# Issuing both score pieces of an attention unit together, and moving 21 more key and query tiles into the attention

**Profile.** How to read it: one execution, slowest core, us unless ns; L and a number is a source line. 1 busy time by engine, 2 the same in 40 slices (tenths; PEclk the granted TensorE clock), 3 DMA queues, 4 the chain that set the end, 5 groups by cost and what they waited for, 6 DMA issues and landing times.

```text
span 815.8 us, 16332 instructions; the slowest of 8 cores (811.2 to 815.8 us)
## 1 busy us (share of the span) xinstructions
PE 779.4 (96%) x5900; PEld 407.5 (50%) x5900; DVE 377.9 (46%) x834; ACT 439.6 (54%) x796; POOL 129.8 (16%) x157
## 2 busy tenths in 40 slices
PE   5899999999999999999999999999799999999996
PEld 2454555446555565655555565655344444444442
DVE  3656555513553735537355553646522222222344
ACT  2444454377677687776876687677122222222433
POOL 1100000100000100001000100001133333322564
PEclk9999999999999999999999999999999999999999
DMA  8974330260001010000100101001472222220596
GB/s 193 244 201 129 104 114 24 45 112 2 1 2 28 2 24 5 2 14 15 27 2 2 27 2 27 2 1 28 69 165 38 39 39 39 39 40 1 185 299 238
DMA packets 18560, 52.42 MB, mean 64 GB/s; under 512 B 2705, under 2 KB 3089, under 8 KB 18226
## 3 DMA queue, kind: packets, MB, share of 16 engines
q0 software_dynamic: 7776, 16.78, 13.4%
q1 hardware_dynamic: 10562, 34.34, 12.9%
q10 hardware_dynamic: 144, 0.26, 0.1%
HBM read 59.76 MB, written 8.39 MB: 84 GB/s over the span
## 4 chain that ended last, share of the span: by engine, by line
PE 92%; DVE 3%; DMA 2%; issue 1%; ACT 1%; DVEq 0%; POOL 0%; ACTq 0%; POOLq 0%
PE psum L935 15%; PE psum L970 15%; PE psum L998 14%; PE psum L918 10%; PE psum L873 10%; PE psum L867 7%; PE psum L1030 7%; PE psum L1013 7%; PE psum L953 4%; PE psum L855 2%; DMA arena<-w_wide 2%; PE psum L965 1%; DVE arena L1302 0%; ACT arena L1087 0%; DVE arena L1306 0%
## 5 line engine op out<-in xcount | busy, mean ns | idle before, releaser
L1072 ACT ACTIVATE arena<-psum 128x256 bf16<-128x256 f32 (+2 forms) x504 | 283.6, 643 | 95.0 <-PE psum L935 68.2
L935 PE MATMUL psum<-arena 128*128 128x130 bf16 x2176 | 152.8, 220 | 1.8 <-DVE arena L1306 1.0
L935 PEld LDWEIGHTS psum<-arena 128*128 128x128 bf16 x2176 | 128.4, 98 | 32.9 <-issue 22.5
L970 PE MATMUL psum<-arena 128*128 128x512 bf16 x512 | 140.4, 385 | 4.2 <-DVE arena L1228 2.2
L998 PE MATMUL psum<-arena 128*128 128x512 bf16 x512 | 118.1, 385 | 0.0
L918 PE MATMUL psum<-arena 64*128 64x512 bf16 (+3 forms) x640 | 108.6, 353 | 5.6 <-ACT arena L1072 4.8
L1102 ACT ACTIVATE arena<-psum,arena 128x512 f32<-128x512 f32 x64 | 44.0, 687 | 126.9 <-PE psum L998 126.9
L1361 DVE SCALAR_TENSOR_TENSOR arena<-arena,psum 128x512 f32<-128x512 f32 x64 | 44.0, 687 | 124.8 <-PE psum L1013 124.8
L873 PE MATMUL psum<-arena 128*128 128x512 bf16 x384 | 89.8, 379 | 0.0
L998 PEld LDWEIGHTS psum<-arena 128*128 128x128 bf16 x512 | 50.6, 99 | 62.0 <-issue 4.2
L867 PE MATMUL psum<-arena 128*128 128x512 bf16 x256 | 64.0, 394 | 6.3 <-DVE arena L1162 5.5
(11 more groups left out here) (91 smaller groups left out, 632.6 us busy)
## 6 DMA issues: line engine op xcount, KB each, us to landing
arena<-x_perm SPq DMA_DIRECT2D x48, 512.0 KB, 5.4
arena<-w_chunk POOLq DMA_DIRECT2D x40, 256.0 KB, 5.2
out_own<-arena SPq DMA_DIRECT2D x15, 512.0 KB, 4.1
arena<-w_y POOLq DMA_DIRECT2D x8, 256.0 KB, 6.2
arena<-wo_r POOLq DMA_DIRECT2D x1, 2048.0 KB, 20.0
arena<-w_wide POOLq DMA_DIRECT2D x4, 256.0 KB, 10.6
arena<-w_wide POOLq DMA_DIRECT2D x1, 1024.0 KB, 13.8
arena<-gpost SPq DMA_DIRECT2D x1, 512.0 KB, 6.3
```

What stands on the lines that cost most here:

```text
L935: mm = engine.matmul(acc, lhsT=PT[n % NPT][:, 2 * kd + m, cb * 128:(cb + 1) * 128], rhs=V[:, kd * 16 + j, h, :], start=(opened.get(bk) != ...
L970: mm = engine.matmul(bank(bk), lhsT=ring[w % NR][:, k, :], rhs=hTo[:, k, t * 512:(t + 1) * 512], start=(k == 0), stop=(k == KC - 1))
L1072: ins = engine.activation(out=PT[n % NPT][:, a0:a1, c0 * 128:c1 * 128], in_=psum[:, a0:a1, c0 * 128:c1 * 128], func=AF.Exp, bias=bias, sca ...
```

**Old kernel.**

| | us |
|---|---|
| three runs | 883.53, 817.62, 817.65 |
| median | 817.65 |
| profiled execution, its own time | 817.37 |
| span of its slowest core (core 4) | 815.8 |
| spans of the other cores | 811.2 to 815.3 |
| busy: TensorE, ScalarE, VectorE, GpSimd | 779.4, 439.6, 377.9, 129.8 |
| share of TensorE in the chain that ended last | 92% |

**Reference program.**

```python
def hybrid_layer(x, layer_idx, w_in, ..., g_pre, g_post):
    h = rms_norm(x, g_pre)
    proj = h @ w_in
    q, k, v, z_a, cb, cc, cx, z_c, ga, gc = jnp.split(proj, idx, axis=-1)
    lam = (jnp.exp(jnp.sum(lambda_q1 * lambda_k1)) - jnp.exp(jnp.sum(lambda_q2 * lambda_k2)) + lam_init)
    ...
    o = diff_attention(q, k, v, lam, alibi_slopes(ATTN_HEADS))   # softmax map 0 - lam * softmax map 1, causal, ALiBi
    o = rms_norm(o, subln_gain) * (1.0 - lam_init)
    y_attn = (o.reshape(B, S, ATTN_WIDTH) * jax.nn.silu(z_a)) @ w_attn_o
    u = causal_depthwise_conv(cc * cx, conv_w)
    y_conv = ((cb * u) * jax.nn.silu(z_c)) @ w_conv_o
    b_a, b_c = jnp.split(b_merge, 2)
    y = jax.nn.sigmoid(ga + b_a) * y_attn + jax.nn.sigmoid(gc + b_c) * y_conv
    out = y @ w_out
    return x + rms_norm(out, g_post)
```

**Patch.** A unit's first piece waits for the exponentials of both pieces of the unit before, so that both pieces follow one another on TensorE, each with its own signal to ScalarE. The list of late key and query tiles grows from 6 to 27 (of 48): heads 1 to 3 keep the queries, the keys of own blocks, and one key tile for the attention. The weights of heads 2 and 3 for them come through the ring of weight buffers, ahead of the other ring weights, so ring numbers shift by 4. A late query tile is waited for only by scores of its own query range. Once all exponentials are dealt, side tiles may also use banks 0 to 3. The order of side tiles, some costs of `deal()`, its bound BACKLOG and the buffers for tanh of z (own ones now) change with it.

```diff
-KQ_FIRST = True
-BACKLOG = 3.5
+BACKLOG = 3
+WHOLE_OF = (1, 1)
+KQ_QUOTA = 0.85
+def whole(n):
+    return n % WHOLE_OF[1] < WHOLE_OF[0]
 def key_query_steps():
-        quota += 0.0 if n < 4 else 1.0 if kd == 1 else 2.0
+        quota += 0.0 if n < 4 else KQ_QUOTA
...
-            waiting += [("k", kd, i // 4, h) for h in range(4)]
-            if kd == 1:
-                waiting += [("q", 0, i // 4, h) for h in range(4)]
-    return steps, waiting
+            t = i // 4
+            if kd == 0:
+                waiting.append(("k", 0, t, 0))
+            else:
+                waiting += [("k", 1, t, h) for h in range(4) if t < 3 or h == 0] + [("q", 0, t, 0)]
+    return steps
+def late_tiles():
+    out = []
+    for h in range(1, 4):
+        out += [("k", 1, 3, h)] + [("k", 0, t, h) for t in range(4)] + [("q", 0, t, h) for t in S_ORDER]
+    return out
+KQ_RING = {("k", 2): 0, ("q", 2): 1, ("k", 3): 2, ("q", 3): 3}
+CONV_W = 4
+MERGE_W = 20
...
 def deal():
-        if kq and KQ_FIRST:
-            return kq[0]
...
+        if kq:
+            w = KQ_RING.get((kq[0][1], kq[0][4]))
+            return kq[0] if w is None or end["w", w] <= now else None
...
+                if p == PIECES_OF[n][0] and len(PIECES_OF[n]) == 2 and p and whole(n):
+                    prior.append(("exp", p - 1))
-                late = [x for x in KQ_LATE if x[3] == h]
+                late = [x for x in KQ_LATE if x[3] == h and (x[0] == "k" or x[2] == s)]
+            if len(bank_free) == 1 and nx["exp"] == len(PIECES):
+                bank_free.update({b: end["exp", len(PIECES) - 1] for b in range(4)})
...
-                did("pe", pick, len(kds) * (0.04 + 0.0535 * ncols(n)))
+                mode = 0.0 if order["pe"] and order["pe"][-1][0] == "qk" else 0.21
+                did("pe", pick, mode + len(kds) * 0.0535 * ncols(n))
...
+                    banks.append(min(bank_free, key=lambda b: (bank_free[b], -b)))
...
             def side_step(i, k):
-                bk = 7
-                if k == 0 and i:
-                    pe.wait_ge(s_out, i)
+                bk = SIDE_BANK[i]
+                if k == 0:
+                    earlier = [j for j in range(i) if SIDE_BANK[j] == bk]
+                    if earlier:
+                        pe.wait_ge(s_out, earlier[-1] + 1)
+                    elif bk < 4:
+                        pe.wait_ge(s_prob, len(PIECES))
```

More of the change, by code:

```diff
@@ L123, in key_query_steps @@
         if kd == 2:
-            waiting.sort(key=lambda x: (x[3], x[0] != "q"))
-            while waiting[0][3] == 0:
-                steps[n].append(waiting.pop(0))
+            steps[n] += waiting
         elif i % 4 == 3:
-            waiting += [("k", kd, i // 4, h) for h in range(4)]
-            if kd == 1:
-                waiting += [("q", 0, i // 4, h) for h in range(4)]
-    return steps, waiting
-KQ_STEPS, KQ_LATE = key_query_steps()
+            t = i // 4
[9 more added lines that the diff above has]
+    return out
+KQ_STEPS, KQ_LATE = key_query_steps(), late_tiles()
 KQ_EARLY = [x for step in KQ_STEPS for x in step]
+KQ_RING = {("k", 2): 0, ("q", 2): 1, ("k", 3): 2, ("q", 3): 3}
+CONV_W = 4
+MERGE_W = 20
 SIDE_STEPS = {"kq": 8, "z": 8, "halo": 2, "cc": 8, "cx": 8, "cb": 8, "zc": 8, "tr": 1}
@@ L172, in deal @@
     cur = None
-    bank_free = 0.0
+    bank_free = {7: 0.0}
+    banks = []
     total_side = sum(SIDE_STEPS[x[0]] * SIDE_MM[x[0]] for x in kq + conv) + NG * (1.83 + 0.23)
@@ L181, in deal @@
     wneed = {"cc": 0, "cx": 1, "cb": 2, "zc": 3}
-    for w in range(6):
-        end["w", w] = -20.0
-    nx["w"] = 6
+    for w in range(NR):
+        end["w", w] = 7.0 + w
+    end["wz"] = 6.0
     def av_of_unit(n):
@@ L197, in side_pick @@
         z = nx["z"]
-        if z < NG and (z <= g + Z_AHEAD) and (z < NZ or ("gate", z - NZ, 3) in end):
+        if z < NG and (z <= g + Z_AHEAD) and (z < NZ or ("gate", z - NZ, 3) in end) and now >= end["wz"]:
             return ("z", z)
+        if kq:
+            w = KQ_RING.get((kq[0][1], kq[0][4]))
+            return kq[0] if w is None or end["w", w] <= now else None
         if nx["conv"] < len(conv):
@@ L204, in side_pick @@
                     return None
-                ws = (4 * x[1], 4 * x[1] + 1)
+                ws = (CONV_W + 4 * x[1], CONV_W + 4 * x[1] + 1)
             else:
-                ws = (4 * x[1] + wneed[x[0]],)
+                ws = (CONV_W + 4 * x[1] + wneed[x[0]],)
             t = when(*[("w", w) for w in ws])
@@ L249, in deal @@
                     cands.append((t, 1.5, ("avm", avm[0])))
-            x = None
+            if len(bank_free) == 1 and nx["exp"] == len(PIECES):
+                bank_free.update({b: end["exp", len(PIECES) - 1] for b in range(4)})
             if cur is not None:
                 cands.append((0.0, 1, ("side",)))
-            elif now >= bank_free:
+            elif now >= min(bank_free.values()):
                 x = side_pick(now)
@@ L256, in deal @@
                     cands.append((0.0, 1, ("open", x)))
-            elif bank_free < 1e8:
-                cands.append((bank_free, 9, None))
+            elif min(bank_free.values()) < 1e8:
+                cands.append((min(bank_free.values()), 9, None))
             ready = [c for c in cands if c[0] <= now and c[2]]
@@ L316, in deal @@
                     sides.append(x)
+                    banks.append(min(bank_free, key=lambda b: (bank_free[b], -b)))
+                    bank_free[banks[-1]] = 1e9
                 x, k = cur
@@ L324, in deal @@
                     cur = None
-                    bank_free = 1e9
                     end["full", len(sides) - 1] = end[item]
@@ L431, in deal @@
                     cands.append((t, rank, item, cost))
-            first_out = [x for x in vec if x[0] == "out"]
-            cands = [c for c in cands if c[2][0] != "out" or c[2] == first_out[0]]
+            heads = {}
+            for x in vec:
+                heads.setdefault(x[0], x)
+            cands = [c for c in cands if c[2] == heads[c[2][0]]]
             ready = [c for c in cands if c[0] <= now]
@@ L445, in deal @@
                 x = sides[item[1]]
-                bank_free = end[item]
+                bank_free[banks[item[1]]] = end[item]
                 if x[0] == "kq":
@@ L461, in deal @@
                 if x[0] in wneed and x[2] == 3:
-                    w = 4 * x[1] + wneed[x[0]] + 6
-                    if w < 24:
-                        pool_q.append(("w", w))
+                    pool_q.append(("w", CONV_W + 4 * x[1] + wneed[x[0]] + NR))
+                if x[0] == "kq" and x[4] > 1 and x == ("kq", *[y for y in KQ_LATE if (y[0], y[3]) == (x[1], x[4])][-1]):
+                    pool_q.append(("w", KQ_RING[x[1], x[4]] + NR))
             elif kind == "epi":
@@ L481, in deal @@
             t = when(*need)
-            if t is not None:
+            if t is not None and item == [x for x in pool_q if x[0] == item[0]][0]:
                 cands.append((t, item, cost))
@@ L493, in deal @@
             end[item] += 7.0
-    return order, sides, clock
+    return order, sides, banks
 def tanh_slot(x):
-    return x[1] % 2 if x[0] == "z" else x[2] % 2
+    return 2 + x[1] % 2 if x[0] == "z" else x[2] % 2
 class Once:
@@ L537, in build_program @@
     out_own = nc.dram_tensor("out_own", [NOWN, D], F32, kind="ExternalOutput").ap()
-    order, SIDES, _ = deal()
+    order, SIDES, SIDE_BANK = deal()
     side_at = {x: i for i, x in enumerate(SIDES)}
@@ L552, in build_program @@
     w_order = []
+    for h in (2, 3):
+        w_order += [4 + h, h]
     for c in range(4):
@@ L647, in build_program @@
         zr = [reg(take(2 * K), 2 * K, F32) for _ in range(2)]
+        tt += [reg(take(2 * K), 2 * K, F32) for _ in range(2)]
         assert o <= ARENA_BYTES, o
@@ L870, in kq_step @@
             def kq_step(what, kd, t, h, bk, kc):
-                w = wk[h] if what == "k" else wq[h]
+                if (what, h) in KQ_RING and (what, kd, t, h) in KQ_LATE:
+                    w = ring[KQ_RING[what, h]]
+                else:
+                    w = wk[h] if what == "k" else wq[h]
                 rhs = hTo[:, kc, t * 512:(t + 1) * 512] if kd == 0 else hTp[t % 2][:, kc, :]
@@ L905, in scores @@
                 for what, kd, t, hh in KQ_LATE:
-                    if hh == h:
+                    if hh == h and (what == "k" or t == s):
                         pe.wait_ge(s_out, side_at["kq", what, kd, t, hh] + 1)
@@ L941, in side_step @@
                 x = SIDES[i]
-                bk = 7
-                if k == 0 and i:
-                    pe.wait_ge(s_out, i)
+                bk = SIDE_BANK[i]
[5 more added lines that the diff above has]
+                        pe.wait_ge(s_prob, len(PIECES))
                 if x[0] == "kq":
+                    if (x[1], x[4]) in KQ_RING:
+                        pe.wait_ge(d_ring[KQ_RING[x[1], x[4]]], 16)
                     mm = kq_step(*x[1:], bk, k)
@@ L955, in side_step @@
                 elif x[0] == "halo":
```

(31 more changed lines are left out.)

**Predicted.** TensorE was taken to bound the kernel wherever the change acts. 817.65 - 26 (pairing) + 6 (input waits) - 4 (extra score banks) + 2 (new waits) gave about 796 us, range 778 to 818.

**After the run.** Change in run time: +0.68%.

The changed kernel takes 822.7 and 822.81 us in its undisturbed executions, 1.0068 times the time of the kernel before (95% interval 1.0051 to 1.0085): about 5 us slower, where 796 us was forecast. (In the other three executions two cores of one die ran at a lower granted clock; the comparison leaves those out.) The profiled execution took 822.81 us, and its slowest core, core 0, spans 821.2 us.

What follows compares the result with a forecast made beforehand.

Steps and rivals of the forecast that it cites:

- the terms 6, 2 and -4: 6 us for blocks waiting for input, 2 us of new TensorE waits, 4 us recovered after the attention.
- TensorE bounds the kernel, so what counts is TensorE time removed, less new waits.: End of projection and mid-attention: TensorE busy all 45 us and 95.35 of 100 us, so its work sets the time.
- Breaking off for a piece costs 0.20 us; paired, 144 units save about 26 us.: Attention: pairing score pieces saves up to 29 us of interruptions, about 26 us as a few are already adjacent.
- 2 us of new TensorE waits.: Attention: a unit's first piece waits for both earlier exponentials; ScalarE idles more, mostly filled by moved tiles, TensorE waits 2 us.
- 37 us leave the projection stage, and 37 us enter the attention, neutral but for 6 us.: Projection to attention: 21 extra late tiles move 37 us, neutral for TensorE, with 6 us allowed for blocks awaiting input.
- The extra score banks recover about 4 us after the attention.: Stretch after the attention, TensorE busy 10.17 of 15 us: extra score banks should recover about 4 us.
- The strongest way to the other side: Attention: ScalarE idle 1.1 us per handover instead of 0.62 lengthens the exponential chain by 69 us; time about 825 us.

**Why the prediction was wrong.**

The forecast was 796 us, faster; measured was 0.7% slower, about 822.7 us. The main cause of the measured outcome is idle time of TensorE: its work fell by 17.2 us, where 26 were forecast, but its idle time rose by 22.6 us, from 36.4 to 59.0, where the terms 6, 2 and -4 allowed for 4. Of the 22.6 us, 10.4 stand in the projection stage, 8.6 in the attention and 3.7 behind it. So moving the tiles costs more than the pairing gives back: with the pairing undone and the rest of the change kept, the kernel took 1.025 times the time before, some 20 us more, and the pairing gives back about 15 of them.

- "TensorE bounds the kernel, so what counts is TensorE time removed, less new waits." The frame held in the attention. With exponentials 83 us shorter the whole change kept its time within 1 or 2 us, so ScalarE's chain does not set it.
- "Breaking off for a piece costs 0.20 us; paired, 144 units save about 26 us." The mechanism was right. With all else of the change in place, pairing cut TensorE's busy time in the attention from 438.7 to 418.6 us, by 20.1 us; without two further falls of the granted clock in the second of these, of about 1.7 us each, it would be an estimated 23.5. The forecast had no term for the clock.
- "2 us of new TensorE waits." This step failed. With the pairing, TensorE's idle time in the attention rose from 10.3 to 18.4 us, so that only 12.0 of the 20.1 us were won. Without the moved tiles it is far worse: the kernel before with pairing alone took 1.026 times its time, TensorE being idle 33.2 us in the attention instead of 9.8; that time holds falls of the clock too, seven on the slowest core, whose attention took 8.8 us more than that of a core with one fall. Less work on TensorE helps only in part, once the order is paired: taking some 35 us of late-tile matmuls out of the changed kernel shortened the attention by 19.6 us.
- "37 us leave the projection stage, and 37 us enter the attention, neutral but for 6 us." This step failed most. The projection stage became 21.7 us shorter, not 31. The tiles had filled gaps: the wait of TensorE for VectorE's copies of turned blocks rose from 5.5 to 12.2 us, that for blocks that VectorE normalises from 2.5 to 4.9, and its idle time in the stage from 13.6 to 24.0 us. With the pairing undone and the rest of the change kept, the attention grew by 40.9 us while the projection stage shrank by 23.4; TensorE's work over the span was the same to 1.2 us, and 15.9 us of idle time came on top. Starting the transposes earlier in the changed kernel bears the reading out in part: the wait for the copies fell to 7.2 us, and on the three cores whose clock stayed at 0.99 or more the scores began 5.9 to 9.0 us earlier, by less busy time as well as by less idle time. No run had the moved tiles without the new order of the side tiles and the new costs of the dealing, so how the 20 us split between those is open. The mean shares of VectorE (22.85 of 45 us) and the DMA engines (0.20) had been read as room; they say nothing of the round trip of one block, which the projection waits for when no tile stands between.
- "The extra score banks recover about 4 us after the attention." They recovered nothing, as there was nothing left to put in them: in the dealt order one of 127 side tiles uses a bank other than 7. The two side tiles that used to run while VectorE finishes the last group moved into the attention, and the wait for that group is bare:

The end of the attention before (core 4; L965 turns the last group's output, L1328 is VectorE's gate), and after it the same of the changed kernel (core 0; L1004, L1374), TensorE's timeline:

```profile
574.64 1.89 PE L970 MATMUL psum<-arena 128*128 128x512 bf16 x8 [0.68 <-DVE arena L1239]
577.74 1.89 PE L970 MATMUL psum<-arena 128*128 128x512 bf16 x8 [1.21 <-DVE arena L1254]
583.25 0.38 PE L965 MATMUL psum<-arena 128*128 128x128 bf16 x4 [3.62 <-DVE arena L1328]
```

```profile
590.01 0.58 PE L1004 MATMUL psum<-arena 128*128 128x128 bf16 x4 [9.20 <-DVE arena L1374]
```

The strongest way to the other side was said to be a chain of exponentials lengthened by 1.1 us of ScalarE's idle time a unit. ScalarE's idle time did rise, from 95.0 to 134.1 us, or 0.93 us for each of 144 units, and the time did end on that side, but not by that chain, as the shorter exponentials show. ScalarE idles because TensorE reaches the next scores late in its list: 121.7 of the 134.1 us end with a score matmul. Pairing and move need one another, since each alone costs some 20 us and both together 5. How the idle time of pairing alone splits between exponentials, group ends and evictions of side tiles is only partly settled: shorter exponentials brought it from about 838 to 825 us, of which some 8 us show on cores with equally many falls of the clock.

**What to carry to other kernels.**

Work that stands between dependent steps of a saturated engine is not free to move: ask of every tile what wait it covers where it is, and read that from the round trip of one block, not from mean shares of the other engines. Fewer switches pay only when there is enough other work to cover the longer handover, and when that work is not all used up before the last dependent wait. When two halves of a change each cost time alone, run each alone before either is put down as a gain. When the slowest of several cores sets the time, compare cores with equally many falls of the clock before a difference of a few microseconds is explained.

**What the runs showed of the hardware that was not expected.**

After some short waits of TensorE the granted clock fell, so that such a wait cost more than itself. In the attention of the changed kernel it fell three times on core 0 and two or three times on every core; in the kernel before, at most twice. Three stretches of 6 us of it, core 0 (the third number from the end of a row is the granted clock), and the same stretches with transposes ahead from block 4 on, where TensorE has the same order and the first scores come 0.9 us earlier:

```profile
200.00:206.00 6.00, 5.18 (x28) 2.02 (x28) 3.80 (x15) 2.19 (x7) 0.00 (x0) 0.72 0.00 0
309.00:315.00 6.00, 4.25 (x26) 1.84 (x23) 5.06 (x17) 3.23 (x7) 0.00 (x0) 0.73 0.01 3
480.00:486.00 6.00, 4.50 (x24) 2.13 (x25) 4.28 (x15) 3.71 (x6) 0.00 (x0) 0.72 0.01 3
```

```profile
200.00:206.00 6.00, 5.53 (x44) 2.72 (x45) 5.29 (x18) 2.75 (x9) 0.86 (x1) 1.00 0.00 0
309.00:315.00 6.00, 6.00 (x56) 3.09 (x54) 4.49 (x16) 3.02 (x4) 1.92 (x2) 1.00 0.16 27
480.00:486.00 6.00, 6.00 (x49) 2.90 (x47) 3.81 (x16) 3.61 (x6) 1.24 (x2) 1.00 0.01 3
```

In each stretch of the first kernel the clock went to the lower level, 1.2 GHz, for part of the 6 us, which makes a mean of 0.72 or 0.73; that is about 1.7 us lost in each (0.28 of 6 us). Just before the first of them TensorE had waited 1.2 us for exponentials and twice for VectorE, 0.5 us in all. In the second kernel the same waits of 1.2, 0.3 and 0.2 us stand in the trace, and the clock stayed at 2.4 GHz. So the waits by themselves do not tell where the clock falls; what else decides it stays open. The attention of the second kernel, with one fall elsewhere, is 3.3 us shorter on core 0 (433.7 against 437.0 us) with the same order; on its slowest core, where the clock fell three times, it is 437.0 us again.

With pairing alone the eight cores ran one program with nearly the same waits, and the attention took 421.8 us with one fall of the clock, 424.7 with three and 430.6 with seven; the idle time in it was 33.3, 33.2 and 33.1 us.

The Trainium skill, page "TensorE: Matmul & The Clock Gate", section "What's actually happening", says that a monitor of TensorE's recent activity lets half or all of the clock pulses through; the two levels in these rows agree with it. The same section of the Trainium skill calls the monitor's window "free-running", not tied to the start of a kernel; no run here shows the window itself.
